# Two transformer blocks with a product-key expert layer: Pool issues the gathers of v two slots ahead of their use

### What does this kernel compute?

```python
def peer_ffn(h, w_q, sub_keys, u, v):
    """h: (B, S, D); w_q: (D, H*K); sub_keys: (2, H, N_KEYS, K/2); u, v: (N_EXPERTS, D)."""
    ...
    def block(xt):                       # 128 tokens
        q = (xt @ w_q).reshape(TOKEN_BLOCK, PEER_HEADS, 2, PEER_HALF_DIM)
        sc = jnp.einsum('thcd,chnd->thcn', q, sub_keys, preferred_element_type=jnp.float32)
        top_s, top_i = lax.top_k(sc, k)
        ...
        g = jax.nn.softmax(best_s, axis=-1)
        pre = jnp.einsum('td,thkd->thk', xt, u[idx], preferred_element_type=jnp.float32)
        coef = (g * jax.nn.gelu(pre, approximate=False)).astype(v.dtype)
        return jnp.einsum('thk,thkd->td', coef, v[idx])
```

### Which lines change?

In slot j of step i Pool issued `u(i, j)` and then `v(i-1, j)`. Now it issues `u(i, j)` and then the v row that is used two slots later. The first v gathers stand in slots 14 and 15 of step 0, and the last two slots of the last step have none. The wait for a free place in the v ring goes along with its gather. The order u, then v, in a slot stays, as do the rings, the users of the rows and the number of gathers.

```diff
         DVE_J = (2, 6, 10, 14)
+        V_LEAD = 2
 ...
                             after(pool, u_used, i * PK + j - R + 1)
                             gather("peer_u", u_ring, u_in, i, j)
-                        if i >= 1:
-                            last = (i - 1) * PK + j - R
+                        n = (i - 1) * PK + j + V_LEAD
+                        if 0 <= n < STEPS * PK:
+                            last = n - R
                             if last >= 0:
                                 if on_dve(last):
                                     pool.wait_ge(v_taken, dve_count(last + 1))
                                 else:
                                     pool.wait_ge(v_used, pe_count(last + 1))
-                            gather("peer_v", v_ring, v_in, i - 1, j)
+                            gather("peer_v", v_ring, v_in, n // PK, n % PK)
```

### What does the profiler show before the change?

One profiled execution on the slowest core, in us unless ns is written; L12 is line 12 of the kernel. 1 busy time (PEld: TensorE's weight loads), 2 busy tenths in 40 slices (PEclk: granted clock), 3 DMA queues, 4 the chain that ended last, 5 costly groups with the idle time before them and its releaser, 6 DMA issues. The chain is left out here.

```text
span 2651.3 us, 25365 instructions
## 1 busy us (share of the span) xinstructions
PE 2109.2 (80%) x7625; PEld 1324.0 (50%) x7625; DVE 1740.6 (66%) x3568; ACT 599.4 (23%) x1374; POOL 1208.2 (46%) x1083
## 2 busy tenths in 40 slices
PE   4985866788775866777879677777887799799999
PEld 4954554444332322334544333333336774688877
DVE  4956348888786776677657587878747562544465
ACT  2134213432222121112112132222211230211121
POOL 0000027777776777777757577887760000000000
PEclk8985888999888989888989888888898887899999
DMA  5741038999999999999999899999984300333222
GB/s 176 285 147 64 17 129 313 340 348 355 345 347 376 358 370 379 388 391 372 385 341 389 320 365 353 347 330 351 377 316 152 121 2 0 111 95 95 79 79 95
DMA packets 266857, 676.48 MB, mean 255 GB/s; under 512 B 25725, under 2 KB 114162, under 8 KB 266738
## 3 DMA queue, kind: packets, MB, share of 16 engines
q0 software_dynamic: 147456, 536.94, 54.4%
q1 hardware_dynamic: 119282, 138.13, 15.6%
HBM read 672.87 MB, written 2.10 MB: 255 GB/s over the span
## 5 line engine op out<-in xcount | busy, mean ns | idle before, releaser
L2145 PE MATMUL bank<-arena 128*128 128x512 f32 x1536 | 841.0, 681 | 308.7 <-DMA arena<-in_peer_v,arena 196.3
L2360 DVE SCALAR_TENSOR_TENSOR arena<-arena,rows 128x1024 f32<-128x1024 f32 x512 | 620.0, 1222 | 237.1 <-DMA arena<-in_peer_u,arena 220.4
L2108 POOL DMA_INDIRECT arena<-in_peer_v,arena x512 | 593.6, 1159 | 234.6 <-issue 141.8
L2108 POOL DMA_INDIRECT arena<-in_peer_u,arena x512 | 599.4, 1171 | 207.7 <-issue 151.0
L2145 PEld LDWEIGHTS bank<-arena 128*128 128x128 f32 x1536 | 304.1, 213 | 692.5 <-issue 361.6
L2373 DVE SCALAR_TENSOR_TENSOR x<-arena,x 128x1024 f32<-128x1024 f32 x128 | 164.4, 1285 | 49.5 <-DMA arena<-in_peer_v,arena 37.3
L145 PE MATMUL bank<-rows_r,parts 128*128 128x512 f32 (+2 forms) x400 | 153.1, 383 | 8.3 <-DVE parts L141 8.3
L2226 ACT ACTIVATE arena<-ident,arena 128x128 f32<-128x128 f32 x384 | 136.2, 394 | 78.2 <-PE bank L2145 35.6
L146 PE MATMUL bank<-hT_r,parts 128*128 128x512 f32 (+2 forms) x400 | 153.3, 383 | 0.0
L147 PE MATMUL bank<-rows_r,parts 128*128 128x512 f32 (+2 forms) x400 | 151.2, 378 | 0.0
L139 DVE CAST parts<-arena 128x2048 fp32r<-128x2048 f32 (+4 forms) x60 | 68.2, 1136 | 112.9 <-DMA arena<-in_w_gate_up 72.6
(11 more groups left out here) (356 smaller groups left out, 3010.6 us busy)
## 6 DMA issues: line engine op xcount, KB each, us to landing
arena<-in_w_in SPq DMA_DIRECT2D x16, 1536.0 KB, 6.8
arena<-in_w_ada SPq DMA_DIRECT2D x12, 2048.0 KB, 10.0
arena<-in_w_gate_up SPq DMA_DIRECT2D x44, 512.0 KB, 5.0
arena<-in_peer_w_q SPq DMA_DIRECT2D x16, 1024.0 KB
arena<-in_w_down SPq DMA_DIRECT2D x22, 512.0 KB, 3.4
arena<-in_peer_u,arena POOLq DMA_INDIRECT x512
arena<-in_peer_v,arena POOLq DMA_INDIRECT x512
arena<-in_w_in SPq DMA_DIRECT2D x8, 1024.0 KB
```

The costliest lines, as they stand in the source:

```text
L2108: nc.gpsimd.indirect_dma_start(out=ring[:, n % R, :], out_offset=None, in_=a[table][0], in_offset=bass.IndirectOffsetOnAxis(ap=expert[:, s ...
L2145: ins = nc.tensor.matmul(psum[half][:, :], diag[:, m % R, :], v_ring[:, n % R, half * 512:(half + 1) * 512], start=(s % PH == 0 and j == 0 ...
L2360: nc.vector.scalar_tensor_tensor(out=u_ring[:, n % R, :], in0=u_ring[:, n % R, :], scalar=1.0, in1=rows[:, tb, :], op0=ALU.mult, op1=ALU.mult,
```

### How long did it take before?

| what | value |
|---|---|
| time, median of 3 | 2662.05 us (2656.26 to 2662.09) |
| profiled execution, span | 2651.3 us |
| PE busy | 2109.2 us (80%) |
| DVE busy | 1740.6 us (66%) |
| Pool busy | 1208.2 us (46%) |
| ACT busy | 599.4 us (23%) |
| gathers of u | 512, issued from 364.1 to 1950.2 us |
| gathers of v | 512, issued from 414.2 to 1978.1 us |
| bytes by gathers | 536.94 MB of 676.48 MB |

### Faster or slower?

Slower: a run takes 1.0% more time than it did.

The changed kernel took 2687.55 us (2672.59 to 2690.84, 4 runs) against 2662.07 us before (2656.26 to 2667.6, 4 runs): a ratio of 1.0103, 95% interval 1.007 to 1.0137. It is slower by 1.0%, where +6 us was the forecast: the two medians lie 25.5 us apart, and the ratio makes it 27 us. The time lies in the stated range of 2640 to 2700 us.

The account below looks back on a forecast made before the run. The prediction took the DMA engines to bound the gather stretch, whose 1475 us stay. Stalls from Pool's hold add 9 us and two slots less at the end give back some 3 us: +6 us, 2668 us, range 2640 to 2700.

Parts of the forecast that it names:

- this hold of Pool on PE: V ring: PE's freeing of a place is awaited two slots earlier, so Pool is four slots ahead at u, not six.
- three deep stalls of 2.9 us each: Gather stretch: about three long Pool waits for PE each lose two u gathers, 2.9 us of DMA work; +9 us.
- The DMA engines as the limit: From 364 to 1978 us, DMA share 0.95 to 1.01 at 350 to 388 GB/s; PE, DVE and Pool have slack.
- 1.44 us of DMA work: DMA cost of one 0.52 MB gather at about 365 GB/s; 1024 of them, 1475 us, stay.
- Getting v earlier only makes u later by two gathers: Gather order: DVE's 212.0 us and PE's 189.9 us of data waits come from the DMA rate, so no gain.
- The strongest way to the other side: Deep stalls are PE waiting for late v, not coefficients; the lead removes them, some 30 us, 2632 us; faster had chance 0.25.
- The 3 us at the end: End of the gathers: two slots less give back some 3 us.

### Why was the prediction right in its direction and too small in its size?

The prediction read the stretch of the gathers as limited by the DMA engines and said that only one thing moves: in a v ring that still has six places, the wait for PE comes two slots earlier, so Pool is held at 4 slots ahead of PE instead of 6 when it issues a u gather (a slot is one u and one v gather). It gave this +9 us, took 3 us off for the end, and arrived at 2668 us; the kernel took 2687.55 us against 2662.07 us, 1.0% more. The direction and the hold were right. Slower was only its likeliest case, at a chance of 0.4, and its own +6 us would lie within 0.3% of the kernel before.

**The main cause is this hold of Pool on PE, shown by itself.** With the order of the gathers as before and only the wait for a freed v place two slots earlier, the kernel took 2691.28 us against 2658.13 us, a ratio of 1.0104; the change itself has 1.0103. One slot closer still (at most 3 slots ahead) took 2829.64 us, a ratio of 1.0631. With a hold at 5 slots, nothing was lost in any of three kernels: lead of one slot 0.9985, lead of two slots with 5 places of u and 7 of v 0.9974, no lead with 5 places each 0.997. TensorE's clock is not the cause: its granted share was lower in the changed kernel (0.874 to 0.876, against 0.882 to 0.896 before), but just as low with the lead of one slot (0.872 to 0.885), which lost nothing, and near that of before with the hold alone (0.883 to 0.889), which lost everything.

**The mis-sized step is the term "three deep stalls of 2.9 us each".** It made +9 us, where the hold alone cost 28 us by its ratio and 33 us by the medians. It rested on the belief that most of Pool's waits for PE don't empty the DMA queue, so that only a few deep ones cost. The deep ones didn't grow: from 450 to 1950 us Pool paused for more than 5 us between two gathers three times before (8.4, 14.1 and 14.5 us, 37 us in all) and five times with the change (5.1 to 9.9 us, 39 us in all). What grew were shorter pauses: those over 1 us, the deep ones among them, went from 29 to 52, and Pool's wait for PE from 77.7 to 131.2 us. And the queue behind Pool is short: the two rings have twelve places, but the trace shows about three gathers under way. From the DMA packets (147456 for 1024 gathers, so 144 for each, taken in order) a gather's last packet ends 4.1 us, in the median, after Pool's instruction for it has ended, in the kernel before as in the changed one. The Trainium skill says the same of what the record means ("Perfetto Trace Analysis", section "DMA Instruction — SWDGE (GPSIMD)"): the end that the profile gives is that of writing descriptors, and the data move later. The packets here agree, by 4.1 us. So in the median the queue covers a stall of about 4 us, by this estimate; when the three deep pauses of the kernel before began it was longer, and the last gather landed 7.2 to 10.0 us later.

With such a short queue ordinary waits of Pool can cost too. The time with at most two gathers under way was 469 of the 1500 us from 450 to 1950 us before, 549 us with the change, 513 us with the hold alone, and 793 us with the hold at 3 slots; in the three kernels with a hold at 5 slots, which lost nothing, it was 450 to 483 us. And Pool used the fifth or sixth slot of lead at 157 of 492 u gathers, which is a regular thing and not three stalls. The wait itself doesn't give the price: Pool waited 104.7 us for PE with the hold alone, but also 86.0 us with a lead of one slot and 89.5 us with 5 places of u and 7 of v, which lost nothing.

**The DMA engines as the limit** is supported but not shown: their share is 0.97 from 450 to 1950 us, and the rate fell from 361 to 354 GB/s in these 1500 us, which is 30 us, and to 329 GB/s with the hold at 3 slots. But the bytes are fixed, so any slower kernel has a lower rate, and a share of 0.97 in a long stretch doesn't say that the engines are always fed: in the changed kernel a stall of Pool from 844.9 to 853.3 us left a share of 0.41 from 850 to 860 us. Pool is nearly as full. In the same stretch of the kernel before it is busy or issuing for 1125.3 + 278.6 = 1404 of 1500 us, 1.45 us for each gather, where the prediction has 1.44 us of DMA work. No run separates the two; in either case Pool has little time to make up for a wait.

**"Getting v earlier only makes u later by two gathers"** was said as a minor point. As a cost it doesn't show: the lead of two slots with 7 places of v is level with no lead at the same hold (0.9974 and 0.997). As a benefit v's earliness doesn't show either. **The strongest way to the other side** was that PE's long waits are for late v rows and the lead removes them, some 30 us to gain. The lead did remove them (189.9 to 62.5 us in 1500 us), and PE then waited for the coefficients instead (69.0 to 167.8 us). With the hold at 5 slots in both, the lead took 165 us of waits for v away and put 92 us of waits for coefficients and 60 us of "issue" in their place, and the kernel's time was the same. So behind the late v row stood the coefficients, which hang on the u rows by the dot product and gelu. **The 3 us at the end** can't be told from the scatter of the executions.

What stays open is why the bound bites between 5 and 4 slots as sharply as it does. Counted by slots of lead that a bound takes away, 46 (bound 5), 203 (bound 4) and 484 (bound 3), the losses of 0, 33 and 169 us (by the medians) don't lie on a line. A shorter lead also makes PE and DVE later, which would lengthen the next wait, but that loop is not shown.

### What carries over to other kernels?

Prefetching one stream earlier in a ring of the same size isn't free: the place has to be free earlier as well. Where one in-order engine issues two streams, the wait for it holds the other stream too, and the other one may be what the chain hangs on. Before moving a load ahead, count how far the issuer really runs ahead of each consumer, and see whether the new bound cuts into that count; and give the lead its places, or leave it.

A wait labelled with a DMA need not be a gain to be had. Ask what would have ended second; here it was the coefficients.

### What did the hardware show that was not expected?

About three gathers of 0.52 MB are under way at a time (a median of 3 in six of the seven kernels profiled, 2 with the hold at 3 slots), although both rings together would allow up to 12, and a gather lands 4.1 us after its instruction in the median. In the kernel before Pool's gather takes 0.95 us in the median and over 1.2 us in 29% of cases, and its length hardly follows the number of gathers under way (means of 1.11 us with 2, 1.17 us with 3 and 1.17 us with 4). What makes the long ones long stays open. Memory for the rings was no limit in the kernel before: two places fewer, 5 and 5, cost nothing (0.997, interval 0.9936 to 1.0003).
